# Sums of squares of four norm groups: two single passes on a rounded part and the rest, in place of one full-precision pass

## The diff under test

The squares of the last four tiles are cut like those of the first four: ScalarE writes `sqG_hi`, VectorE `sqG_lo`, and TensorE sums both in single passes with a rounded copy of `ones`, which ScalarE makes once. The rounding of tile n stands in ScalarE's order behind `y_hi` of tile n - 3 for tiles 4 and 5, and behind `y_hi` of tile n - 2 for tiles 6 and 7. The subtraction stands in VectorE's order behind the square, or behind the sample state for tile 4.

```diff
-        same64r = at("same64r", [P, P], MEMV + 2560, F32R)
+        same64r, onesr = [at(n, [P, P], MEMV + 2560 + 512 * j, F32R) for j, n in enumerate(("same64r", "onesr"))]
...
             def group_sum(n):
-                if n < 4:
-                    pe.wait_ge(s["same64_ready"], 1)
-                    pe.wait_ge(s["sqf_lo"], n + 1)
-                else:
-                    pe.wait_ge(s["sqf_ready"], n + 1)
+                pe.wait_ge(s["same64_ready"], 1)
+                pe.wait_ge(s["sqf_lo"], n + 1)
+                left = (onesr if GN[n] < 4 else same64r)[:, :]
                 for h in range(2):
                     hs = slice(h * HALF, (h + 1) * HALF)
                     b = take(("gn", n, h), at="main" if n < 4 else "sums")
-                    if n < 4:
-                        T.matmul(bank[b][:, 0:HALF], same64r[:, :], sqG_hi[n % 2][:, hs], start=True, stop=False)
-                        ins = T.matmul(bank[b][:, 0:HALF], same64r[:, :], sqG_lo[n % 2][:, hs], start=False, stop=True)
-                    else:
-                        ins = T.matmul(bank[b][:, 0:HALF], ones[:, :], sqG[n % 2][:, hs], start=True, stop=True)
-                    done(ins, ("gn", n, h))
+                    T.matmul(bank[b][:, 0:HALF], left, sqG_hi[n % 2][:, hs], start=True, stop=False)
+                    done(T.matmul(bank[b][:, 0:HALF], left, sqG_lo[n % 2][:, hs], start=False, stop=True), ("gn", n, h))
...
+            V(onesr[:, :], ones[:, :], ACT.Copy)
             V(same64r[:, :], same64[:, :], ACT.Copy).then_inc(s["same64_ready"], 1)
...
             for n in range(1, 4):
                 y_hi(n)
+                if n < 3:
+                    squares_hi(3 + n)
             for n in range(4, 8):
                 group_rms(n)
                 y_hi(n)
+                if n + 2 < 8:
+                    squares_hi(n + 2)
                 if n == 5:
                     cut_hi(B_OUT[1][0])
...
             group_square(4)
             sample_state(3)
+            squares_lo(4)
             group_square(5)
+            squares_lo(5)
             for h in range(HEADS):
                 y_part(4 + h)
                 if h < 2:
                     group_square(6 + h)
+                    squares_lo(6 + h)
                 if h == 1:
                     cut_lo(B_OUT[1][0])
```

## What the kernel has to compute

```python
y_a = (rmsnorm(o_a, gdn_norm_g) * jax.nn.silu(zh)).reshape(B, T, GDN_V)     # 4 heads x 128
y_b = group_rmsnorm(sB * u, SC_GROUPS, sc_norm_g)                           # 4 groups x 64
y_c = group_rmsnorm(o_c.transpose(0, 2, 1, 3).reshape(B, T, SB_W), SB_HEADS, sb_norm_g)
x = x + jnp.concatenate([y_a, y_b, y_c], axis=-1) @ w_mix_out
```

## The kernel as it stood

| what | value |
|---|---|
| time, median of 3 (lowest to highest) | 936.49 us (935.69 to 937.97) |
| time of the profiled execution | 935.17 us |
| its span in the trace | 933.4 us |
| TensorE matmuls busy | 918.6 us (98%) |
| VectorE / ScalarE / GpSimd busy | 648.6 / 442.7 / 165.9 us |
| granted TensorE clock | 1.0 of full speed |
| sums of the last four groups on TensorE | 332.6 to 347.8 us of the span |
| first half of the output projection | 324.4 to about 358.2 us |

### Profiler output for the unedited kernel

One profiled execution on the slowest core, in us unless ns is written; L12 is line 12 of the kernel. 1 busy time (PEld: TensorE's weight loads), 2 busy tenths in 40 slices (PEclk: granted clock), 3 DMA queues, 4 the chain that ended last, 5 costly groups with the idle time before them and its releaser, 6 DMA issues.

```text
span 933.4 us, 16803 instructions
## 1 busy us (share of the span) xinstructions
PE 918.6 (98%) x6905; PEld 835.6 (90%) x6905; DVE 648.6 (69%) x1058; ACT 442.7 (47%) x793; POOL 165.9 (18%) x195
## 2 busy tenths in 40 slices
PE   8999999999899999999999999999999999999998
PEld 7899889999889878798788999999999999888886
DVE  7626888866876765642657999999999999435321
ACT  6644454644576544554564444444444445333310
POOL 0071101101856330000002122222222220000000
PEclk9999999999999999999999999999999999999999
DMA  8624143124304183254705312222222224322221
GB/s 306 219 98 147 46 155 117 47 77 135 93 4 137 42 286 123 91 169 180 283 1 199 96 49 88 91 91 91 91 91 90 70 70 180 120 68 91 86 84 57
DMA packets 75330, 106.34 MB, mean 114 GB/s; under 512 B 2766, under 2 KB 54134, under 8 KB 74870
## 3 DMA queue, kind: packets, MB, share of 16 engines
q1 hardware_dynamic: 75254, 105.27, 34.4%
HBM read 94.89 MB, written 10.37 MB: 113 GB/s over the span
## 4 chain that ended last, share of the span: by engine, by line
PE 55%; DVE 2%; ACT 1%; issue 0%; DVEq 0%; ACTq 0%
PE bank L1250 8%; PE bank L1252 8%; PE bank L1251 8%; PE bank L554 5%; PE bank L553 5%; PE bank L552 5%; PE bank L482 3%; PE bank L500 2%; PE bank L502 2%; PE bank L501 2%; PE bank L578 1%; PE bank L1064 1%; PE bank L580 1%; PE bank L579 1%; PE bank L1066 1%; PE bank L1065 1%
## 5 line engine op out<-in xcount | busy, mean ns | idle before, releaser
L2206 DVE TENSOR_TENSOR wlo<-wraw,whi 128x2048 fp32r<-128x2048 f32 (+1 forms) x56 | 126.1, 2252 | 101.7 <-ACT whi L1657 93.0
L1657 ACT ACTIVATE whi<-wraw 128x2048 fp32r<-128x2048 f32 (+1 forms) x58 | 109.3, 1885 | 100.4 <-PE bank L554 72.8
L514 PE MATMUL bank<-hhi,whi 128*128 128x320 f32 x352 | 115.3, 328 | 0.0
L516 PE MATMUL bank<-hhi,wlo 128*128 128x320 f32 x352 | 108.8, 309 | 0.0
L515 PE MATMUL bank<-hlo,whi 128*128 128x320 f32 x352 | 108.7, 309 | 0.0
L514 PEld LDWEIGHTS bank<-hhi,whi 128*128 128x128 f32 x352 | 66.2, 188 | 4.1 <-issue 2.6
L515 PEld LDWEIGHTS bank<-hlo,whi 128*128 128x128 f32 x352 | 66.2, 188 | 1.6 <-issue 1.0
L516 PEld LDWEIGHTS bank<-hhi,wlo 128*128 128x128 f32 x352 | 66.1, 188 | 0.0
L553 PE MATMUL bank<-wlo,hhi 128*128 128x512 f32 x150 | 58.4, 389 | 0.0
L554 PE MATMUL bank<-whi,hlo 128*128 128x512 f32 x150 | 58.4, 389 | 0.0
L552 PE MATMUL bank<-whi,hhi 128*128 128x512 f32 x150 | 58.4, 389 | 0.0
(11 more groups left out here) (498 smaller groups left out, 2655.4 us busy)
## 6 DMA issues: line engine op xcount, KB each, us to landing
wraw<-in_w_in SPq DMA_DIRECT2D x13, 1024.0 KB, 5.4
wraw<-in_w_gate SPq DMA_DIRECT2D x11, 1024.0 KB, 5.4
wraw<-in_w_up SPq DMA_DIRECT2D x11, 1024.0 KB, 5.3
wraw<-in_w_down SPq DMA_DIRECT2D x10, 1024.0 KB, 5.1
kTs<-in_cache_sb_k SPq DMA_DIRECT2D x8, 512.0 KB, 4.5
vraw<-in_cache_sb_v SPq DMA_DIRECT2D x8, 512.0 KB, 5.2
wraw<-in_w_mix_out SPq DMA_DIRECT2D x4, 1024.0 KB, 7.7
kmT<-in_cache_mem_k SPq DMA_DIRECT2D x8, 512.0 KB, 6.3
```

The costliest lines, as they stand in the source:

```text
L514: T.matmul(o, wh[:, k, cs], hhi[:, k, hs], start=(k == 0), stop=False)
L516: ins = T.matmul(o, wl[:, k, cs], hhi[:, k, hs], start=False, stop=(k == KD - 1))
L1657: V(wv(whi, i), wv(wraw, i), ACT.Copy).then_inc(s["w_hi_ready"], 1)
L2206: V.tensor_tensor(wv(wlo, i), wv(wraw, i), wv(whi, i).bitcast(F32), ALU.subtract)\
```

## Expected

The prediction took TensorE to bound six steps and the norm chain the last two. Roundings 2.2 us plus copy 0.3 us made about 2.5 us slower: 938.9 us, range 936.8 to 940.6.

## Timing with the edit

Run time stayed within half a per cent, up by 0.3%.

The kernel after took 939.77 us in the median (938.9 to 941.04) against 937.42 us for the kernel before on the same chip: ratio 1.003, interval 1.0021 to 1.004, so the medians lie 2.35 us apart; the ratio stands for 2.8 us, with an interval of about 2.0 to 3.7 us. The kernel after is slower.

What follows compares the result with a forecast made beforehand.

Steps and rivals of the forecast that it cites:

- What bounds the stage: First half of the output projection: TensorE limits the first six steps, the chain of the group's norm the last two.
- TensorE's gain turns into wait: Group sums, steps two to five: cheaper passes save 0.34 us a group, 1.3 us in all, becoming a longer wait.
- Three roundings, 3 x 0.74 = 2.2 us, push the cut: ScalarE's order: three roundings move the weight block's cut from 342.2 to about 344.4 us, and the last step equally.
- The copy of the ones: Ahead of the first delta rule block: the extra rounded copy costs about 0.31 us, like its neighbour.
- Nothing downstream gives it back: After the changed stage: the about 2.5 us lost stays lost, since TensorE is 98% busy.
- The rival, subtractions held up beside GpSimd: VectorE's subtractions on the norm chain: two held a microsecond each would give about 941 us; no chance of its own.

## Review

### Why the prediction held, and where its sum was off

The prediction was about 2.5 us slower, 938.9 us, between 936.8 and 940.6 us; measured were 939.77 us against 937.42 us, 2.35 us slower by the medians and 2.8 us by the ratio. **The main cause is the chain of the last groups' norms, not TensorE:** ScalarE's new roundings, and VectorE's new subtraction ahead of a square that one of them waits for, stand in program order ahead of the square roots and of a weight block's cut. GpSimd's last tile, which the last of the eight projection steps needs, ends 2.01 us later (32.25 instead of 30.24 us, counted as all such times here from the first matmul of the first step). The longer wait ahead of the seventh step was also followed by a fall of TensorE's clock, which cost another 0.85 us, and the extra copy cost 0.20 us. 2.01 + 0.85 + 0.20 is about 3.1 us, inside the interval of 2.0 to 3.7 us.

**What bounds the stage: right.** It was said that the last two of the eight steps follow GpSimd's tiles. After the change TensorE waits 1.97 us ahead of the seventh step. Before, of these two steps only the eighth waited for GpSimd, 0.39 us.

**TensorE's gain turns into wait: right, its size too small.** The sum had 1.3 us, from the mean duration of a record. Passes overlap, so the spacing counts: from the last projection matmul ahead of a group's sums to the second one behind them it is 1.53 us before (332.41 to 333.94) and 1.04 us after (334.17 to 335.21): 0.49 us in the first group, 2.0 us for four such groups. With the cheaper passes alone the first half of the projection took 0.64 us less and the kernel 0.09% less. In the full change nothing of it is left, since ScalarE no longer waits for TensorE's sums there.

**"Three roundings, 3 x 0.74 = 2.2 us, push the cut": the total was near, the terms were wrong.** The cut moved by 2.03 us. With the four roundings alone, read by nobody, it moved by 1.28 us and GpSimd's end by 1.25 us: the first two cost 0.12 us together, the third 0.43 and the last 0.73, nearly its whole length. The other 0.75 us come from a step the prediction left out. VectorE's first subtraction (0.94 us) stands ahead of its second square, and ScalarE must round that square before its first square root, which so starts 9.91 instead of 9.04 us after the first step's start. Swapping the two on VectorE gave back 0.63 us of it.

**The copy of the ones, taken as 0.31 us: 0.20 us.** From the delta rule's products that start just ahead of the copy to the projection's first step it is 37.98 to 38.00 us in four kernels with the copy (37.99 in the kernel after) and 37.79 or 37.80 in three without (37.79 in the kernel before).

**"Nothing downstream gives it back": right, but a part was missing.** The profile of after lags by 4.63 us where the second half of the projection starts and still by 4.6 us at the end of the span. The part that the prediction did not have is the clock. After the 1.97 us wait the granted clock fell to 0.50, the 1.2 GHz level, and matmuls took 0.63 instead of 0.39 us. With 12 extra passes put into that wait, which left 0.60 us of it, the clock stayed at 1.00, GpSimd's end did not move and the half was 0.85 us shorter; the median was 939.05 us. The Trainium skill (TensorE: Matmul & The Clock Gate, Part 1: The HAM clock gate) says that the clock follows how busy the array has been and has these two levels; this trace agrees with the levels.

**The rival, subtractions held up beside GpSimd: it happened and did not matter.** Two of the four took 1.49 and 1.51 us instead of 0.82, both starting while GpSimd subtracted. The Trainium skill (SBUF — State Buffer, Who interferes with whom) says that a VectorE instruction with two SBUF inputs contends with a GpSimd instruction that reads SBUF; this trace agrees. They lie in VectorE's waits: the first ends at 342.64 us, the square root that VectorE needs next at 342.72; the second ends at 347.61, the weight cut that it needs next at 347.87. TensorE does wait for them, 0.33 and 0.57 us ahead of two group sums, but it still has 1.97 us to wait ahead of the seventh step. With the subtractions alone the time stayed (ratio 1.0001, 0.9992 to 1.001); there GpSimd's tiles were held up in their place.

That the total came so near is in part luck. The roundings were taken 0.9 us too dear, the subtraction ahead of the square (0.75 us) and the clock (0.85 us) were not in the sum, and the copy was 0.1 us too dear.

What stays open is how often each fall of the clock takes part in the medians. The fall at about 253 us is usual on both sides, so the 2.35 us between the medians hold little of it, and the 4.6 us between the two profiles too much. Six of the seven executions of the kernel after have a mean granted clock of 0.995 or 0.996; the seventh has 0.998 and took 938.9 us, and which of the two falls it lacked is not recorded.

### What to carry to other kernels

A cheaper pass on the busiest engine is worth only what the next wait leaves of it; here 2.0 us of TensorE's time became 0.64 us with the cheaper passes alone. Before adding helper passes on other engines, find the instruction whose program order they delay, here a square root and a weight cut that the last two steps wait for. Follow each added pass through the queues of both engines: here a 0.94 us subtraction ahead of a square that another engine needed cost 0.75 us, and moving it behind that square gave 0.63 us back. Count a new wait on TensorE with what its clock may cost afterwards.

### What was not expected of the hardware

- Giving TensorE 12 more passes made its stage 0.85 us shorter, because the clock did not fall. Waits of 1.97 and 1.95 us ahead of the seventh projection step (the full change, and the same with the second square first) were followed by a fall to 0.50; waits of 0.60, 0.88 and 1.03 us there (12 extra passes, roundings alone, cheaper passes alone) were not.
- The same wait need not have the same effect: TensorE waited 2.53 us for GpSimd at about 250 us in the profiles of before and after, and the clock fell afterwards in the one of after (0.76 from 252 to 254 us, 0.50 from 254 to 256 us), not in the one of before. The lag of after grew from 0.30 us at the end of that wait (252.00 against 251.70) to 1.55 us at 288 us, before any changed instruction ran.
- When VectorE's subtraction started first (subtractions alone), GpSimd's tile was the one that grew, from 1.57 to 2.17 us; when GpSimd started first (the full change), the subtraction grew from 0.82 to 1.49 us.
